# A gather stage behind an output projection: the projection and the first queries done by token tile

### Which function is being tuned?

```python
def first_block(...):                      # one layer
        h = h + jnp.concatenate([attn, rec], axis=-1) @ w_out[layer]
        hn = rmsnorm(h, norm2_g[layer])
        h = h + peer(hn, peer_wq[layer], peer_subkeys[layer], peer_u[layer], peer_v[layer])
        ...
    return rmsnorm(h, normf_g)

def peer(x, wq, subkeys, u, v):
    B, S, D = x.shape
    T = B * S
    xt = x.reshape(T // PEER_TOKEN_BLOCK, PEER_TOKEN_BLOCK, D)

    def one(xb):
        qp = (xb @ wq).reshape(PEER_TOKEN_BLOCK, PEER_HEADS, 2, PEER_DKEY // 2)
        s = jnp.einsum('thcd,hcnd->thcn', qp.astype(jnp.float32), subkeys.astype(jnp.float32))
        v1, i1 = lax.top_k(s[:, :, 0], PEER_TOPK)
        v2, i2 = lax.top_k(s[:, :, 1], PEER_TOPK)
        cand = (v1[..., :, None] + v2[..., None, :]).reshape(PEER_TOKEN_BLOCK, PEER_HEADS, PEER_TOPK * PEER_TOPK)
        cidx = (i1[..., :, None] * PEER_NKEYS + i2[..., None, :]).reshape(PEER_TOKEN_BLOCK, PEER_HEADS, PEER_TOPK * PEER_TOPK)
        sc, p = lax.top_k(cand, PEER_TOPK)
        eidx = jnp.take_along_axis(cidx, p, axis=-1)
        gates = jax.nn.softmax(sc, axis=-1)
        ue = u[eidx]
        ve = v[eidx]
        act = jax.nn.gelu(jnp.einsum('td,thkd->thk', xb, ue).astype(jnp.float32), approximate=False)
        return jnp.einsum('thk,thkd->td', (gates * act).astype(x.dtype), ve)

    return lax.map(one, xt).reshape(B, S, D)
```

### What was edited?

The output projection runs for tile 0 first (`outproj_part(j, 0, ...)`, four units), then query unit 0 and 1 for tile 0; the projection of tile 1 follows behind them, and DVE adds its residual in two places among the first top-16 work. The modulation loads ahead of the last output projection unit's weights are cut to seven (`ADA_LATE + 6`), the other eight are issued behind it. Query weights 0 and 1 are loaded into a part of the arena that is dead at that time (its columns are those of row buffers 11 to 14), and the other six into ring slots in a new order; gathers 11 and 13 wait until the two units have been used for both tiles. The 48 column matmuls move from ahead of the `v` rows to between `v` rows 16 and 63, and the modulation that needs them from `u` row 55 to `u` row 108. Sums of squares and their root are done by tile. The other edits renumber semaphore counts.

```diff
 LAST_PE = [max(n for n in V_PE if n // SLOTS == tt) for tt in range(TT)]
+QUERY_AS = (20, 21, 18, 19, 24, 25, 22, 23)
+OUT_BANK = ((0, 1, 6, 2), (0, 6, 1, 7))
 BATCH = [(0, 0, 1), (0, 1, 1)] + [(tt, h, 2) for tt in range(TT) for h in range(0, PH, 2) if tt or h]
...
             eng.wait_ge(row_in[p % GRING], 16 * (p // GRING + 1))
+
+        def query_weights(j):
+
+            return arena[:, 11264 + 2048 * j:13312 + 2048 * j] if j < 2 else slot(QUERY_AS[j], 0, 2048)
+
+        def query_landed(eng, j):
+
+            eng.wait_ge(landed[QUERY_AS[j] % RING], 16 * (QUERY_AS[j] // RING + 1))
         def own(tt):
...
             sp.dma_start(hT[:, :, :], xT).then_inc(x_in, 16)
-            for name in ("inproj", "outproj", "peerq"):
+            for name in ("inproj", "outproj"):
                 g0 = UNIT0[name]
...
                     if g == 16:
-                        load_ada(ADA_OPS)
+                        load_ada(ADA_LATE + 6)
+            load_ada(ADA_OPS)
+            for j in range(UNITS["peerq"]):
+                if j == 0:
+                    sp.wait_ge(rec_row, 2)
+                elif j == 1:
+                    sp.wait_ge(at_s, 6)
+                elif j < 6:
+                    sp.wait_ge(unit_done, UNIT0["outproj"] + j - 1)
+                else:
+                    sp.wait_ge(unit_done, UNIT0["peerq"] + j - 3)
+                s = QUERY_AS[j] % RING
+                sp.wait_ge(landed[s], 16 * (QUERY_AS[j] // RING))
+                sp.dma_start(query_weights(j), w_d["peerq"][j]).then_inc(landed[s], 16)
             sp.wait_ge(unit_done, SPLIT0)
...
                     pool.wait_ge(idx_ready, 2 + n // 32)
+                if p in (11, 13):
+                    pool.wait_ge(unit_done, UNIT0["peerq"] + (p - 11) // 2 + 1)
                 if p >= GRING and p % 2 == 0:
...
                              scale=rs_tok[:, tt:tt + 1]).then_inc(sc_in, 1)
+            token_squares(0)
             query_in(0, 0)
-            token_rstd()
-            act.wait_ge(norm_rs, 2)
+            token_rstd(0)
             scores_in(0)
             query_in(1, 0)
+            scores_in(1)
+            token_squares(1)
             query_in(0, 1)
-            scores_in(1)
+            token_rstd(1)
             query_in(1, 1)
...
             ada_ops(ADA_DONE[13])
+            def residual(tt, j):
+
+                if tt == 0:
+                    dve.wait_ge(out_first, j + 1)
+                else:
+                    dve.wait_ge(unit_done, UNIT0["outproj"] + j + 1)
+                h2 = hT[:, 2 * j:2 * j + 2, own(tt)]
+                v.tensor_tensor(h2, bank[OUT_BANK[tt][j]][:, 0:256].rearrange("p (b t) -> p b t", b=2), h2, ALU.add
+                                ).then_inc(h_new, 1)
+                dve.wait_ge(h_new, 4 * tt + j + 1)
+                for k in (2 * j, 2 * j + 1):
+                    v.tensor_scalar(xn[:, k, own(tt)], hT[:, k, own(tt)], col("norm2", k), None, ALU.mult
+                                    ).then_inc(norm_out, 1)
             for j in range(4):
-                g = UNIT0["outproj"] + j
-                ada_ops(ADA_DONE[g])
-                dve.wait_ge(unit_done, g + 1)
-                h2 = flat(hT[:, 2 * j:2 * j + 2, :])
-                v.tensor_tensor(h2, bank[g % 2][:, :], h2, ALU.add).then_inc(h_new, 1)
-                dve.wait_ge(h_new, j + 1)
-                for k in (2 * j, 2 * j + 1):
-                    v.tensor_scalar(xn[:, k, :], hT[:, k, :], col("norm2", k), None, ALU.mult).then_inc(norm_out, 1)
+                ada_ops(ADA_LATE + 3 + j)
+                residual(0, j)
             ada_ops(ADA_OPS)
...
             dve.wait_ge(peer_in, 32)
-            for b in range(2):
-                top_rows(b, 0, 2)
-                top_pairs(b)
-                top_index(b)
+            top_rows(0, 0, 2)
+            top_pairs(0)
+            top_index(0)
+            for j in range(3):
+                residual(1, j)
+            top_rows(1, 0, 2)
+            residual(1, 3)
+            top_pairs(1)
+            top_index(1)
             dve.wait_ge(hn_t, 2)
...
                     seq.mark(v.tensor_scalar(small[:, 44:45], col("qn"), HD ** -0.5, None, ALU.mult))
-                if n == 55:
+                if n == 108:
                     dve.wait_ge(mcol_ps, 16)
...
                 ins.then_inc(rec_t, 1)
-            def outproj_half(j, half):
+            def outproj_part(j, tt, half):
                 g = UNIT0["outproj"] + j
                 w = slot(g, 0, 2048).rearrange("p (b k c) -> p b k c", b=2, k=KT)
+                o = bank[OUT_BANK[tt][j]]
+                if tt == 0 and half == 0:
+                    pe.wait_ge(landed[g % RING], 16 * (g // RING + 1))
                 for b in range(2):
                     for k in range(4 * half, 4 * half + 4):
-                        ins = t.matmul(bank[g % 2][:, b * T:(b + 1) * T], w[:, b, k, :], S["cat"][:, k, :],
+                        ins = t.matmul(o[:, b * P:(b + 1) * P], w[:, b, k, :], S["cat"][:, k, own(tt)],
                                        start=(b == 0 and k == 0), stop=(k == KT - 1), skip_group_check=True)
                 if half:
-                    ins.then_inc(unit_done, 1)
+                    ins.then_inc((out_first, unit_done)[tt], 1)
             for u in range(4):
...
             pe.wait_ge(at_cat, 6)
-            unit_start(UNIT0["outproj"])
-            outproj_half(0, 0)
+            wait_unit_out(pe, UNIT0["outproj"] - 2)
+            outproj_part(0, 0, 0)
+            wait_unit_out(pe, UNIT0["outproj"] - 1)
+            outproj_part(1, 0, 0)
             rec_transpose(0)
             rec_transpose(1)
-            unit_start(UNIT0["outproj"] + 1)
-            outproj_half(1, 0)
-            pe.wait_ge(rec_cat, 8)
-            outproj_half(0, 1)
-            outproj_half(1, 1)
-            unit_start(UNIT0["outproj"] + 2)
-            features(UNIT0["outproj"] + 2, S["cat"])
-            token_sums(range(0, 4))
-            unit_start(UNIT0["outproj"] + 3)
-            features(UNIT0["outproj"] + 3, S["cat"])
+            outproj_part(2, 0, 0)
+            pe.wait_ge(rec_cat, 4)
+            for j in range(3):
+                outproj_part(j, 0, 1)
+            outproj_part(3, 0, 0)
+            outproj_part(3, 0, 1)
             def row_transposes(q):
                 tt, b = q // 2, [2, 3, 6, 7][q]
                 if b == 7:
-                    pe.wait_ge(norm_rs, 2)
+                    pe.wait_ge(norm_rs, 3)
                 for k in range(4):
...
                 g = UNIT0["peerq"] + j
-                w = slot(g, 0, 2048).rearrange("p (b k c) -> p b k c", b=2, k=KT)
+                w = query_weights(j).rearrange("p (b k c) -> p b k c", b=2, k=KT)
                 at = (bank[5], bank[1])[j] if tt == 0 else bank[g % 2]
                 if tt == 0:
-                    unit_start(g)
-                elif j == 1:
-                    pe.wait_ge(q0_in, 2)
+                    query_landed(pe, j)
+                    pe.wait_ge(rec_cat, 8)
                 for k in range(KT):
-                    if j == 0 and tt == 0:
-                        pe.wait_ge(norm_out, KT + k + 1)
+                    if j == 0:
+                        pe.wait_ge(norm_out, KT * tt + KT + k + 1)
                     for b in range(2):
                         ins = t.matmul(at[:, b * P:(b + 1) * P], w[:, b, k, :], xn[:, k, own(tt)],
                                        start=(k == 0 and b == 0), stop=(k == KT - 1), skip_group_check=True)
                 ins.then_inc((sc_first, unit_done)[tt], 1)
+            def second_tile(j):
+
+                if j == 2:
+                    pe.wait_ge(q0_in, 2)
+                if j == 3:
+                    pe.wait_ge(norm_rs, 2)
+                outproj_part(j, 1, 0)
+                outproj_part(j, 1, 1)
             query(0, 0)
-            token_sums(range(4, KT))
+            token_sums(0)
             scores(0)
             query(1, 0)
-            query(0, 1)
+            second_tile(0)
             scores(1)
             row_transposes(0)
             row_transposes(1)
+            for j in range(1, 4):
+                second_tile(j)
+            query(0, 1)
+            token_sums(1)
             query(1, 1)
             for j in range(2, 8):
                 g = UNIT0["peerq"] + j
-                unit_start(g)
-                features(g, xn)
+                query_landed(pe, j)
+                wait_unit_out(pe, g - 2)
+                features(g, xn, w=query_weights(j))
                 if j < 4:
                     row_transposes(j)
                 if j % 2:
                     scores(2 + j // 2 - 1)
             for b in range(5, 9):
                 scores(b)
-            pe.wait_ge(sc_in, 8)
-            columns(0, 0, 16, MCOL_AT[0])
             def v_row(c, n):
...
                 v_row(c, n)
+                if n == 15:
+                    pe.wait_ge(sc_in, 8)
+                if 16 <= n < 64:
```

(74 more changed lines are left out.)

### Where does the old version spend its time?

The page is one execution under the profiler, slowest core; times in us unless marked ns, Lnnn a source line. Parts: engine busy times, 40 slices in busy tenths (PEclk is TensorE's granted clock), DMA queues, the critical chain, the costliest instruction groups (busy, mean ns, idle before and its releaser), DMA issues.

```text
span 1574.7 us, 20565 instructions
## 1 busy us (share of the span) xinstructions
PE 1380.0 (88%) x7520; PEld 1024.0 (65%) x7520; DVE 1026.2 (65%) x1818; ACT 502.2 (32%) x846; POOL 585.6 (37%) x630
## 2 busy tenths in 40 slices
PE   8899999777777777777788789999999998999998
PEld 7788987222222222322233279999999996899998
DVE  5996699748475666758444467677777457554544
ACT  2222113111121211221111147534444666443442
POOL 1421056666666767667676610122221002000000
PEclk9999998999999999999999999999999998999999
DMA  9956599999999999999999975688985341334540
GB/s 376 328 208 228 201 376 376 397 376 371 379 394 370 394 381 403 376 374 407 376 404 389 359 274 181 238 307 315 323 296 183 134 151 65 121 140 182 189 171 27
DMA packets 114079, 454.16 MB, mean 288 GB/s; under 512 B 12048, under 2 KB 29600, under 8 KB 100816
## 3 DMA queue, kind: packets, MB, share of 16 engines
q0 software_dynamic: 81616, 297.84, 49.7%
q1 hardware_dynamic: 32384, 155.31, 27.0%
HBM read 452.06 MB, written 1.05 MB: 288 GB/s over the span
## 4 chain that ended last, share of the span: by engine, by line
PE 49%; DMA 17%; issue 13%; DVE 10%; POOL 9%; ACT 1%; SPq 0%; POOLq 0%; DVEq 0%; ACTq 0%
PE psum L2198 16%; DMA arena<-v_d,arena 12%; POOL arena L518 9%; PE psum L1822 8%; PE psum L2212 8%; DVE arena L1359 3%; PE psum L2093 3%; PE psum L1765 3%; DMA arena<-u_d,arena 3%; PE psum L1853 1%; DMA arena<-w_ada 1%; PE psum L1880 1%; PE psum L1837 1%; PE psum L1778 1%; PE psum L1762 1%
## 5 line engine op out<-in xcount | busy, mean ns | idle before, releaser
L2093 PE MATMUL psum<-arena 128*128 128x512 f32 x952 | 475.3, 626 | 163.3 <-DMA arena<-v_d,arena 161.3
L2093 PEld LDWEIGHTS psum<-arena 128*128 128x128 f32 x952 | 165.5, 192 | 469.6 <-DMA arena<-v_d,arena 345.0
L1359 DVE CUSTOM_DVE_ANT_0 arena<-arena,psum 128x1024 f32<-128x1024 f32 x256 | 307.7, 1219 | 219.6 <-DMA arena<-u_d,arena 218.3
L518 POOL DMA_INDIRECT arena<-u_d,arena x256 | 242.4, 947 | 178.0 <-issue 77.4
L518 POOL DMA_INDIRECT arena<-v_d,arena x256 | 240.6, 940 | 91.7 <-issue 74.9
L1034 DVE TENSOR_TENSOR wlo<-ring,whi 128x2048 fp32r<-128x2048 f32 x69 | 158.1, 2292 | 86.4 <-ACT whi L586 86.4
L745 ACT ACTIVATE arena<-ident,arena 128x128 f32<-128x128 f32 x238 | 89.6, 397 | 390.4 <-PE psum L2093 347.0
L2198 PE MATMUL psum<-xh,whi 128*128 128x256 f32 x704 | 202.5, 288 | 1.3 <-DVE xl L1028 1.1
L2198 PE MATMUL psum<-xl,whi 128*128 128x256 f32 x704 | 199.5, 283 | 0.0
L2198 PE MATMUL psum<-xh,wlo 128*128 128x256 f32 x704 | 199.5, 283 | 0.0
L586 ACT ACTIVATE whi<-ring 128x2048 fp32r<-128x2048 f32 x69 | 131.2, 1902 | 23.7 <-PE psum L1822 18.9
(11 more groups left out here) (309 smaller groups left out, 2291.7 us busy)
## 6 DMA issues: line engine op xcount, KB each, us to landing
ring<-w_ffn SPq DMA_DIRECT2D x44, 1536.0 KB, 6.8
second<-w_ada POOLq DMA_DIRECT2D x64, 384.0 KB, 6.4
arena<-w_ada SPq DMA_DIRECT2D x50, 384.0 KB, 8.6
ring<-w_inproj SPq DMA_DIRECT2D x14, 1024.0 KB, 8.1
ring<-w_qkv SPq DMA_DIRECT2D x12, 1024.0 KB, 4.9
ring<-w_l0in SPq DMA_DIRECT2D x10, 1024.0 KB, 5.6
ring<-w_peerq SPq DMA_DIRECT2D x8, 1024.0 KB, 6.2
sq<-w_ada SPq DMA_DIRECT2D x14, 384.0 KB, 7.1
```

The source lines that it names most:

```text
L518: g.indirect_dma_start(S["rows"][:, p % GRING, :], None, u_d if kind == "u" else v_d, bass.IndirectOffsetOnAxis(S["idx"][:, n // SLOTS, n ...
L1359: v.tensor_tensor_reduce(row, row, xrow[n // SLOTS], 1.0, 0.0, ALU.mult, ALU.add, S["act"][:, n // SLOTS, n % SLOTS:n % SLOTS + 1]).then_i ...
L2093: ins = t.matmul(vacc[tt][:, at], S["diag"][:, c % DIAGS, :], row[:, at], start=(n % SLOTS == 0), stop=(n == LAST_PE[tt]))
```

### How long did it take before?

| what | value |
|---|---|
| median of 3 runs | 1571.43 us (1567.58 to 1572.51) |
| the profiled execution's own time | 1576.49 us |
| its span in the profile | 1574.7 us |
| busy share: PE / DVE / ACT / POOL | 88% / 65% / 32% / 37% |
| first and last issue of a `u` gather | 198.7 and 854.1 us |
| last issue of a `v` gather | 899.4 us |
| granted clock of TensorE over the span | 0.986 |

### What happened to the run time?

About level: a run takes 0.31% more time than it did.

| | before | changed |
|---|---|---|
| median of 34 runs each | 1570.12 us (1560.48 to 1576.94) | 1573.79 us (1566.32 to 1584.62) |
| ratio, with its 95% interval | 1 | 1.0031 (1.0017 to 1.0045) |
| span of the profiled execution | 1574.7 us | 1572.4 us |
| first gather | 198.7 us | 192.9 us |

The change made the kernel slower by 0.31%, some 4.9 us (0.0031 x 1570.12; the interval gives 2.7 to 7.1; the two medians lie 3.7 apart). The two profiled spans stand the other way round, which says nothing: single executions of either kernel lie up to 18 us apart. One thing that differs from execution to execution is TensorE's clock. Between 1200 and 1400 us, where nothing was changed, it was granted 0.97 in the trace of before and 1.00 in that of the changed kernel.

What follows compares the result with a forecast made beforehand. DMA engines were taken to bound the kernel from the first gather on; gather 32 coming 6 to 11 us earlier, likeliest 8.5, gave 1571.4 - 8.5 = 1562.9 us, predicted as 1563, range 1557 to 1570.

Steps and rivals of the forecast that it cites:

- DMA bounds the gather stage: From the first gather on, DMA engines bound the kernel, share 0.97 at once and 1.00 later; PE and DVE have slack.
- An earlier start moves the whole stream: Start of the gather stream: an earlier start is worth what it moves the whole stream; gather 32 8.5 us earlier, likeliest.
- The third batch comes 4 to 7 us earlier: DVE's third batch of indices, at 244.6 us before, should come only 4 to 7 us earlier.
- The estimate of the start: Tile 0's last residual about 165 us, query weights 166 to 169, first gather near 184.5, 14 us earlier.
- 4.7 us of slack ahead of gather 32: Between DVE's third batch at 244.6 us and gather 32 at 249.3, the kernel before had 4.7 us of slack.
- The moved columns bring nothing: Moved column matmuls and modulation lie on engines with slack and bring nothing.
- The way to the other side: Gathers 11 and 13 wait, a late third batch idles DMA, columns delay `v` rows: 1573 us; chance of slower 0.06.

### Why was the prediction wrong?

The prediction said 1563 us, 8.5 us faster. The kernel became 0.31% slower (ratio 1.0031, interval 1.0017 to 1.0045).

**The main cause.** The third batch of expert indices (heads 2 and 3 of the first tile) sets when gather 32 and all later gathers go out, and the change made it late: 253.66 us instead of 244.57 in the traces, 7.4 us of it within the changed stretch. The step that failed is the one that let this batch come 4 to 7 us earlier. TensorE had to wait 4.6 us for the weights of query unit 0 and then ran that query at a low clock, and all of it stands ahead of the third batch. By 260 us the changed kernel had moved 2.6 MB less than the one before, 6.8 us of the stream at 385 GB/s, of which 1.7 us lie ahead of the change, and from there on the DMA engines are full almost to the end of the gathers in both. When the third batch alone was delayed in the kernel before, by 10 us of needless matmuls, the kernel lost 0.50% (0.33 to 0.68) with nothing of the change in it. And when the weights of query unit 0 were loaded ahead of the modulation loads, with the new order of work kept, the time was that of the kernel before (ratio 0.9996, interval 0.9976 to 1.0017).

**That DMA bounds the gather stage** was right: a DMA share of 1.00 and 384 and 387 GB/s from 300 to 900 us in the two kernels.

**"An earlier start moves the whole stream"** was the step of principle that failed. The first gather did start 5.8 us earlier, and with the query weights early even 10.6, and neither made the kernel faster. With the first gather held back again by 6 us, the changed kernel kept its time within what the intervals can tell (1.0037, interval 1.0018 to 1.0057, against 1.0031). The first two batches only allow 32 gathers. By the code, DVE works on seven rows and then takes up the scores of the third batch, and has worked on only 16 when that batch's indices are done. In the kernel before it didn't have to wait for those scores, which were there 1.1 us ahead of it; in the changed kernel it waited 10.03 us for them, and 10.00 with the query weights early. So the time that the early rows gained was spent waiting for TensorE. The start of the stream isn't the start of what comes behind gather 32.

**"The third batch comes 4 to 7 us earlier"** was the step that turned the sign. Counted from the first matmul of the output projection, the batch took 92.6 us before (244.57 - 152.00) and 100.0 in the changed kernel (253.66 - 153.67), 7.4 more. (The other 1.7 of the 9.1 lie ahead of the change.) On TensorE, the scores of this batch came 8.6 us later by the same count (225.49 - 153.67 against 215.24 - 152.00). Of these, 4.6 us went by while it stood for the weights of query unit 0, and 2.9 because that query then ran at a low clock (6.58 us instead of 3.73, granted clock 0.62 from 174 to 181 us). The other 1.1 are mostly the projection in matmuls of half the width, 28.6 us instead of 27.7 without the transposes and sums that stand in it; they were hidden, as DVE had taken the scores up only 1.1 us after they were there. With those weights loaded ahead of the modulation loads the stretch took 94.7 us, 2.1 more than before: 0.3 of waiting for the weights of query unit 1 and 1.7 of that query at a low clock (5.47 instead of 3.74). The prediction let the moved work shorten the chain to the third batch, but TensorE has all of it ahead of query unit 2 in either order, and in the kernel before it had no gap there that a new order could fill.

**The estimate of the start** had two terms mis-sized. The last residual of tile 0 was put at 165 us and came at 170: a unit for one tile costs 3.73 us, so four take 15, which from 152.0, where the projection began in the kernel before, gives 167 and not 165; the projection began at 153.67, and the last residual took one more. The query weights were put at 166 to 169 us and let TensorE start at 173.6. They share full DMA engines (389 to 408 GB/s) with eight modulation loads, an output projection unit and the sub-keys, and took 14.7 us to land. The prediction named them as the later input, but didn't ask what a wait does to the clock, nor that it delays the third batch as much as the first.

**"4.7 us of slack ahead of gather 32"** was mis-sized as well. In the changed kernel and in all five variants that were run, gather 32 follows the third batch by 3.3 us (256.98 - 253.66 in the changed kernel, 251.71 - 248.39 with the query weights early, 256.82 - 253.50 with the batch alone delayed). By the code, it also waits until DVE has used 18 rows, and rows 16 and 17 stand behind the indices. So of the 4.7 us seen before, only 1.4 were slack. It fits that the batch alone delayed by 8.9 us moved gather 32 by 7.5 (256.82 against 249.29).

**"The moved columns bring nothing"** was right: with columns and modulation put back alone, the changed kernel stayed at 1.0038 (1.0016 to 1.0060). They only move 2 MB of loads from 267 to 446 us, a step of 5 us in the gather times that both kernels pay, so the times of single gathers between the two places can't be compared.

**The way to the other side** that the prediction named was half right. A late third batch that idles the DMA engines is what happened, at 1573.8 us for the 1573 named, but not through the waits of gathers 11 and 13 (they went out at 214.17 and 216.73 us, and the query units that they wait for were done at 205.2 and 210.5) or through the columns; it came through the query weights. The prediction worked out no sum for that 1573, so its nearness is luck.

**What stays open.** No run brought the third batch forward of where it was before, so whether the earlier start pays then isn't shown.

### What carries over to other kernels?

Where a stream is fed in batches, ask which batch sets its rate, and follow the chain to that one; here an early first batch only filled the buffers. A DMA share that is low in one stretch isn't yet a loss: count what has been moved up to the point from which the engines stay full. Work that is moved behind the first result on a busy engine is still ahead of the second. When a change makes a consumer earlier, look at what its loads share the DMA engines with: order them by when they are needed, and count a wait of TensorE together with the low clock behind it.

### What did the runs show of the hardware?

- A wait was followed by a low clock, whose price differed from execution to execution. Behind 4.6 us of waiting the 32 matmuls of a query unit took 6.58 us instead of 3.73, behind 4.65 and 4.76 us in two variants 6.01 and 5.26, so 1.5 to 2.9 us on top of the wait. In the run with half of the second tile's projection left out, TensorE waited 1.25 and 2.58 us with 3.10 us of matmuls between; 8 matmuls later, 16 matmuls of sums took 3.41 us instead of 1.84 (granted clock 0.50 from 195 to 199 us).
- The clock also fell with hardly a wait. With the weights of query unit 0 early, TensorE was idle for 0.34 us between 169 and 181 us, and yet the next query took 5.47 us instead of 3.74 (granted clock 0.76 from 174 to 181 us); behind 0.22 us in the run named above it took 3.84. The runs don't show why.
- Two 1 MB loads of query weights, issued from 159.04 us on while the DMA engines were full, took 14.7 us to land (median of the two), the 1 MB unit issued 5 us ahead of them 5.4 us.
